# Group norm of the RWKV branch: per-head sums in 16 partitions, gate products and means in the recurrence's tail

**Trace summary.** The page is one execution under the profiler, slowest core; times in us unless marked ns, Lnnn a source line. Parts: engine busy times, 40 slices in busy tenths (PEclk is TensorE's granted clock), DMA queues, the critical chain, the costliest instruction groups (busy, mean ns, idle before and its releaser), DMA issues.

```text
span 3114.2 us, 61464 instructions
## 1 busy us (share of the span) xinstructions
PE 2898.8 (93%) x24496; PEld 2759.2 (89%) x24496; DVE 2035.4 (65%) x3170; ACT 1343.3 (43%) x1897; POOL 167.2 (5%) x288
## 2 busy tenths in 40 slices
PE   1799999999999999998999999889799999999997
PEld 1789898999988888888999999888789999998997
DVE  7877898777567666664446566664676666665445
ACT  1265334333355555553445444223354444443443
POOL 0111012222000000000000000011000000000000
PEclk7899999999999999999999999999899999999999
DMA  9977578899545555554554555400335555554552
GB/s 389 317 241 246 166 239 267 300 301 305 199 151 188 188 189 189 187 190 151 183 183 147 176 159 163 136 3 4 122 136 176 182 182 189 182 182 162 189 187 96
DMA packets 407683, 586.92 MB, mean 188 GB/s; under 512 B 20416, under 2 KB 368704, under 8 KB 390016
## 3 DMA queue, kind: packets, MB, share of 16 engines
q1 hardware_dynamic: 384864, 517.28, 49.7%
q0 software_dynamic: 20480, 67.13, 6.2%
q10 hardware_dynamic: 2208, 0.66, 0.1%
HBM read 582.91 MB, written 2.10 MB: 188 GB/s over the span
## 4 chain that ended last, share of the span: by engine, by line
PE 79%; DVE 11%; DMA 4%; issue 2%; ACT 2%; SPq 0%; DVEq 0%; POOL 0%; POOLq 0%; ACTq 0%
PE bank L465 17%; PE bank L466 17%; PE bank L467 16%; PE bank L472 15%; PE bank L473 8%; PE bank L1198 3%; DMA late_ring<-w_ada_turned_dram 2%; DVE wlo L399 2%; DVE ring L2018 1%; DVE late_ring L2055 1%; DMA ring<-w_ada_turned_dram 1%; ACT whi L388 1%; PE bank L758 1%; DMA ring<-w_in_dram 1%; DVE mats L2626 1%
## 5 line engine op out<-in xcount | busy, mean ns | idle before, releaser
L399 DVE TENSOR_TENSOR wlo<-ring,whi 128x1024 fp32r<-128x1024 f32 x908 | 1086.5, 1220 | 510.8 <-ACT whi L388 509.2
L388 ACT ACTIVATE whi<-ring 128x1024 fp32r<-128x1024 f32 x908 | 940.1, 1052 | 873.9 <-PE bank L467 577.8
L465 PE MATMUL bank<-hx,whi 128*128 128x256 f32 (+3 forms) x2720 | 782.3, 288 | 32.8 <-DVE wlo L399 25.8
L467 PE MATMUL bank<-hx,wlo 128*128 128x256 f32 (+3 forms) x2720 | 774.4, 285 | 0.0
L466 PE MATMUL bank<-hx,whi 128*128 128x256 f32 (+3 forms) x2720 | 773.8, 284 | 0.0
L472 PE MATMUL bank<-hx,whi 128*128 128x512 f32 x2112 | 741.1, 394 | 1.6 <-DVE wlo L399 1.1
L473 PE MATMUL bank<-hx,wlo 128*128 128x256 f32 x2112 | 594.7, 282 | 0.0
L465 PE MATMUL bank<-xs,whi 128*128 128x256 f32 (+1 forms) x1920 | 542.8, 283 | 42.1 <-DVE xs L458 41.4
L465 PEld LDWEIGHTS bank<-hx,whi 128*128 128x128 f32 x2720 | 516.7, 190 | 46.5 <-DVE wlo L399 23.9
L466 PE MATMUL bank<-xs,whi 128*128 128x256 f32 (+1 forms) x1920 | 543.5, 283 | 0.0
L467 PE MATMUL bank<-xs,wlo 128*128 128x256 f32 (+1 forms) x1920 | 540.4, 281 | 0.0
(11 more groups left out here) (323 smaller groups left out, 2576.5 us busy)
## 6 DMA issues: line engine op xcount, KB each, us to landing
ring<-w_in_dram SPq DMA_DIRECT2D x136, 1024.0 KB, 5.9
ring<-w_up_dram SPq DMA_DIRECT2D x88, 1024.0 KB, 5.1
ring<-w_down_dram SPq DMA_DIRECT2D x88, 1024.0 KB, 4.8
ring<-w_gate_up_dram SPq DMA_DIRECT2D x88, 1024.0 KB, 5.1
late_ring<-w_ada_turned_dram POOLq DMA_DIRECT2D x256, 256.0 KB, 4.6
ring<-w_oab_dram SPq DMA_DIRECT2D x32, 1024.0 KB, 5.6
ring<-w_ada_turned_dram SPq DMA_DIRECT2D x28, 1024.0 KB, 7.5
ring<-w_out_dram SPq DMA_DIRECT2D x16, 1024.0 KB, 5.3
```

Source lines behind the costliest of these rows:

```text
L388: nc.scalar.activation(half_of(whi, u, h, n), ring[:, u % PLAN[phase][3], h * n // 2:(h + 1) * n // 2], ACT.Copy)\
L399: nc.vector.tensor_tensor(half_of(wlo, u, h, n), ring[:, u % PLAN[phase][3], h * n // 2:(h + 1) * n // 2], half_of(whi, u, h, n).bitcast(F ...
L465: nc.tensor.matmul(out_ap, a[0], b[0], start=start, stop=False, **kw)
L467: return nc.tensor.matmul(out_ap, a[1], b[0], start=False, stop=stop, **kw)
```

**Old kernel.**

- median of three runs: 3112.95 us
- profiled execution: 3115.91 us, span 3114.2 us
- granted TensorE clock over the span: 0.973
- TensorE busy: 2898.8 us (93%)
- VectorE busy: 2035.4 us (65%)
- ScalarE busy: 1343.3 us (43%)
- share of the chain that ended last: PE 79%, DVE 11%, DMA 4%

**Reference program.**

```python
y = rwkv7_scan(r_h, jnp.exp(log_w).reshape(hs), k_h, v_h, -kk, kk * a_h)
mean = jnp.mean(y, axis=-1, keepdims=True)                    # over the 64 channels of a head
var = jnp.mean(jnp.square(y - mean), axis=-1, keepdims=True)
y = (y - mean) * lax.rsqrt(var + GN_EPS)
y = y.reshape(bsz, seq_len, RWKV_W) * ln_x_w.astype(f32) + ln_x_b.astype(f32)
bonus = jnp.sum(r_h * k_h * r_k.astype(f32), axis=-1, keepdims=True) * v_h
y = y + bonus.reshape(bsz, seq_len, RWKV_W)
return (y * g.astype(f32)).astype(zr.dtype)                   # g = sigmoid(gd) @ g_up
...
mix = jnp.concatenate([y_conv, y_rwkv], axis=-1) @ w_out      # 2048 x 2048
h = h + rmsnorm_2(mix, g_post_mix)
```

**Patch.** Mean, variance and everything behind them are computed for the last 258 tokens alone (`MIX_AT:NT`), those that the projection reads. The sums of squares of all eight tiles are gathered in 16 partitions, one a head, by products with a selecting matrix; one root and one reciprocal over 16 partitions follow, and sixteen products with a broadcast column of the identity spread the result over the 64 partitions of each head. The gate's products of all tiles and the means of six tiles are issued between the steps of the recurrence's last group; the gate is copied to SBUF. Only unit 0 of the projection's weights is split ahead of it; scale, shift, bonus and gate of the tiles are done within the first units of the projection, and the second barrier is gone.

```diff
...
@@ -521,6 +521,9 @@
             (2, NT), (2, NT), (2, NT), (2, NT))
         per_head = yconv[0:RH, KW - 1, :]
         blend = yconv[:, KW - 2, :]
+        y_heads = aa[0:RH, 0, 0:NMIX]
+        y_gate = zr[:, KW:2 * KW, MIX_AT:NT]
+        y_tail = zr[:, 0:KW, MIX_AT:NT]
         tiles = work[:, 0:7 * KW * NT].rearrange("p (k t) -> p k t", k=7 * KW)
         R_AT, K_AT, V_AT, A_AT = KW, 2 * KW, 3 * KW, 6 * KW
         B_AT = 5 * KW
@@ -1461,29 +1464,54 @@
                     carried(h)
                 if more:
                     bonus(n)
+            gup = ring[:, 3, 0:2 * W].rearrange("p (k n) -> p k n", k=2)
+
+            def gates(js):
+                for j in js:
+                    if j >= 3:
+                        pe.wait_ge(centred, j - 2)
+                    products(bank[:, j % 3, 0:NMIX], [(gup[:, k, j * P:(j + 1) * P], gd[:, k, MIX_AT:NT]) for k in range(2)])\
+                        .then_inc(gate_tiles, 1)
+
+            def means(js, at=0):
+                for j in js:
+                    pe.wait_ge(gate_copied, j + 1)
+                    nc.tensor.matmul(bank[:, at + j % 3, 0:NMIX], const("heads"), y_tail[:, j, :], start=True, stop=True)\
+                        .then_inc(mean_raw, 1)
+
             h = NG - 1
             after(h)
             um(h)
+            pe.wait_ge(gate_landed, 32)
+            gates(range(3))
             qt(h)
             r2(h)
+            pe.wait_ge(y_read, NG - 1)
+            means(range(3))
             sums(h)
-            for n in range(3):
-                hop(h, n)
+            gates(range(3, 6))
+            hop(h, 0)
+            means(range(3, 6))
+            hop(h, 1)
+            gates(range(6, KW))
+            hop(h, 2)
             carried(h)
             phase_end(pe, 16)
 
 
-            for j in range(KW):
-                nc.tensor.matmul(bank[:, j, 0:NT], const("heads"), zr[:, j, :], start=True, stop=True).then_inc(mean_raw, 1)
+            means(range(6, KW), 3)
             for j in range(KW):
                 pe.wait_ge(y_squared, j + 1)
-                nc.tensor.matmul(bank[:, j, 0:NT], const("heads"), kk[:, j, :], start=True, stop=True).then_inc(var_raw, 1)
-            pe.wait_ge(gate_landed, 32)
-            gup = ring[:, 3, 0:2 * W].rearrange("p (k n) -> p k n", k=2)
+                last = nc.tensor.matmul(bank[0:RH, 2, 0:NMIX], pick_heads(j), kk[:, j, MIX_AT:NT], start=j == 0, stop=j == KW - 1)
+            last.then_inc(kk_summed, 1)
+            pe.wait_ge(kk_inverse, 2)
             for j in range(KW):
-                pe.wait_ge(var_read, j + 1)
-                products(bank[:, j, 0:NT], [(gup[:, k, j * P:(j + 1) * P], gd[:, k, :]) for k in range(2)]).then_inc(gate_tiles, 1)
-            phase_end(pe, 17)
+                for e in range(2):
+                    last = nc.tensor.matmul(bank[e * RN:(e + 1) * RN, j, 0:NMIX],
+                                            const("ident")[0:RH, 2 * j + e:2 * j + e + 1].to_broadcast([RH, RN]), y_heads,
+                                            start=True, stop=True)
+                last.then_inc(kk_spread, 1)
+            phase_end(pe, 17, meet=False)
 
 
             def mix(i):
@@ -1493,8 +1521,11 @@
                     for k in range(2):
                         is_split(pe, "mix2", u, k, i)
                         for m in range(KW):
-                            if not first(i) and u == 0 and k == 0:
-                                pe.wait_ge(evac["mix2"], i * KW + (m + 1 - KW))
+                            if u == 0 and k == 0:
+                                if first(i):
+                                    pe.wait_ge(kk_scaled, KW + m + 1)
+                                else:
+                                    pe.wait_ge(evac["mix2"], i * KW + (m + 1 - KW))
                             last = threefold(bank[:, m, 0:NMIX], [x[:, k, m * P:(m + 1) * P] for x in w],
                                              [x[:, u % 2, k * NMIX:(k + 1) * NMIX] for x in (xhi, xlo)], u == 0 and k == 0,
                                              u == 7 and k == 1)
@@ -1899,24 +1930,38 @@
                     copy_y(h)
                 copy_w1(g, 3)
                 copy_w1(g, 4)
+                if not more:
+                    act.wait_ge(bonus_ready, NG - 1)
+                    nc.scalar.activation(tiles[:, R_AT:R_AT + KW, 0:META], yM[:, :, 0:META], ACT.Copy)
                 for k in range(4):
                     copy_tokens(g, k)
                 if h:
                     copy_y(h)
+            def copy_gates(js):
+                for j in js:
+                    act.wait_ge(gate_tiles, j + 1)
+                    nc.scalar.activation(y_gate[:, j, :], bank[:, j % 3, 0:NMIX], ACT.Copy).then_inc(gate_copied, 1)
+
+            def square_y(js):
+                for j in js:
+                    act.wait_ge(centred, j + 1)
+                    nc.scalar.activation(kk[:, j, MIX_AT:NT], y_tail[:, j, :], ACT.Square).then_inc(y_squared, 1)
+
             copy_xl(NG - 1)
             copy_um(NG - 1)
-            nc.scalar.activation(tiles[:, R_AT:R_AT + KW, 0:META], yM[:, :, 0:META], ACT.Copy)
+            copy_gates(range(3))
+            square_y(range(3))
+            copy_gates(range(3, 6))
+            square_y(range(3, 6))
+            copy_gates(range(6, KW))
             copy_y(NG - 1)
             phase_end(act, 16)
-            ahead(round_unit, "conv2", 3, True)
-
-            for j in range(KW):
-                act.wait_ge(centred, j + 1)
-                nc.scalar.activation(kk[:, j, :], zr[:, j, :], ACT.Square).then_inc(y_squared, 1)
-            for j in range(KW):
-                act.wait_ge(var_raw, j + 1)
-                nc.scalar.activation(zr[:, KW + j, :], bank[:, j, 0:NT], ACT.Sqrt, scale=1.0 / RN, bias=epsc[:, 1:2]).then_inc(var_read, 1)
-            phase_end(act, 17)
+            round_half("mix2", 0, 0, 0)
+            square_y(range(6, KW))
+            act.wait_ge(kk_summed, 2)
+            nc.scalar.activation(y_heads, bank[0:RH, 2, 0:NMIX], ACT.Sqrt, scale=1.0 / RN, bias=epsc[0:RH, 1:2]).then_inc(kk_rooted, 1)
+            round_half("mix2", 0, 0, 1)
+            phase_end(act, 17, meet=False)
 
             def mix(i, last):
 
@@ -1925,7 +1970,10 @@
                 if first(i):
                     for u in range(2):
                         round_x("mix2", u, i, src(u))
+                    round_unit("mix2", 1, 0)
                 for u in range(2, 8):
+                    if first(i) and u >= 4:
+                        act.wait_ge(y_normed, 2 * (u - 4) + 2)
                     round_x("mix2", u, i, src(u))
                     round_unit("mix2", u, i)
                     if last and u == 4:
@@ -2743,45 +2791,60 @@
                 add_g(g, 4)
                 if more:
                     take_bonus(n)
+            def centre(js, at=0):
+                for j in js:
+                    dve.wait_ge(mean_raw, j + 1)
+                    nc.vector.scalar_tensor_tensor(y_tail[:, j, :], bank[:, at + j % 3, 0:NMIX], -1.0 / RN, y_tail[:, j, :],
+                                                   ALU.mult, ALU.add).then_inc(centred, 1)
+
+            def gate_y(js):
+                for n in range(js.start, js.stop + 1):
+                    if n < js.stop:
+                        dve.wait_ge(kk_scaled, KW + n + 1)
+                        step.wait()
+                        ins = nc.vector.scalar_tensor_tensor(y_tail[:, n, :], y_tail[:, n, :], param("ln_b", n), lw[:, n, MIX_AT:NT],
+                                                             ALU.add, ALU.add)
+                    else:
+                        step.wait()
+                    if n > js.start:
+                        nc.vector.tensor_tensor(y_tail[:, n - 1, :], y_tail[:, n - 1, :], y_gate[:, n - 1, :], ALU.mult)\
+                            .then_inc(y_normed, 1)
+                    if n < js.stop:
+                        step.mark(ins)
+
             h = NG - 1
             take_qt(h)
             take_r2(h)
-            for n in range(3):
+            centre(range(3))
+            take_hop(h, 0)
+            centre(range(3, 6))
+            for n in range(1, 3):
                 take_hop(h, n)
             phase_end(dve, 16)
-            ahead(rest_unit, "conv2", 3, True)
-
-
-            for j in range(KW):
-                dve.wait_ge(mean_raw, j + 1)
-                nc.vector.scalar_tensor_tensor(zr[:, j, :], bank[:, j, 0:NT], -1.0 / RN, zr[:, j, :], ALU.mult, ALU.add)\
-                    .then_inc(centred, 1)
-            dve.wait_ge(centred, KW)
-            for at in range(KW + 3):
-                step.wait()
-                if at < KW:
-                    dve.wait_ge(var_read, at + 1)
-                    last = nc.vector.reciprocal(zr[:, KW + at, :], zr[:, KW + at, :])
-                j = at - 1
-                if 0 <= j < KW:
```

(34 more changed lines are left out.)

**Estimate beforehand.** Ahead of the projection, weight splitting and then VectorE were taken as the bound, from 2212 us TensorE. 37.4 - 8.5 (longer tail) - 14.5 (new chain) = 14.4 us gained, so 3098.5 us, range 3091 to 3107 us.

**Outcome.** New time over old: 0.9952, so close to no change.

The changed kernel takes 3096.69 us (median of five runs, 3093.69 to 3101.03), the kernel before 3112.95 us (five runs). The ratio is 0.9952, with a 95% interval from 0.9941 to 0.9963: 14.9 us gained, between 11.5 and 18.4 (the two medians alone lie 16.3 us apart). The profiled execution's span is 3099.4 us (before 3114.2 us).

A forecast was written before the change was run, and what follows sets the result against it.

The forecast's parts named there:

- The chain runs through the splitting of weights, then through VectorE's reciprocals: Between recurrence output's last read and projection's first product, 37.4 us: TensorE not the bound; eight full-tile reciprocals take 14.8 us.
- The tail grows by 7 to 9 us, say 8.5: Recurrence's tail: 7.2 us of gate products and 3.0 us of means moved in, partly filling TensorE's waits.
- 12.5 to 16 us, say 14.5, behind the tail: New chain from the tail's end to the projection: drain, means, summing products, table load, root, reciprocal, spreading products.
- The table load of 1.3 us: Behind the tail, between summing products and root: counted as 1.3 us of the new chain.
- The spreading products: Behind the reciprocal: sixteen products of about 0.43 us each, 6.9 us, or 3.5 us if both halves of a tile overlap.
- VectorE's late gating could starve the projection: Strongest adverse case: 16 late operations, about 7 us, and unit 1's rounding starve it some 8 us; with tail effects, 3118 us.
- What is won ahead of 2212 us reaches the end: From the projection's first product at 2212 us TensorE is the bound, so time gained earlier should reach the kernel's end.

**Why the prediction was right, and where its terms were off.**

The prediction was 3098.5 us, with a gain of 14.4 us; the kernel gained 14.9 us by the ratio (11.5 to 18.4), with medians of 3096.69 us against 3112.95 us.

**Main cause.** Between the end of the recurrence's tail and the projection's first product VectorE's queue was the bound. It stood in the chain with the rests of the weights (4.63 us), and from the first reciprocal on it was busy for 23.7 of the 25 us ahead of that product. Chain and busy time of the kernel before:

```profile
2176.26 4.63 DVE wlo L399 x4
...
2186.07 1.86 DVE work L2764
...
2187.00:2212.00 25.00, 6.66 (x30) 5.19 (x29) 23.74 (x35) 2.93 (x9) 0.00 (x0) 0.74 0.34 127
```

The change empties this queue, and the distance falls from 37.4 to 13.7 us; 8.5 us are given back in a longer tail. Undone one at a time in the changed kernel, three parts each cost time in the trace: eight full-tile roots and reciprocals in place of one each, 4.9 us (3101.4 us in all); shift and gate of the tiles ahead of the projection, 7.0 us (3102.5 us); two units of weights split ahead of the last centring, 3.8 us (3102.1 us). About 1 us of the last figure is a lower clock in the spreading products. The fourth part, gate products and means in the tail, was a loss as it stands: put back behind the tail, the kernel took 3091.3 us, 5.4 us less than the changed one. These shares don't add up to 14.7 us (4.9 + 7.0 + 3.8 - 5.8 = 9.9), as each was taken out with the others in place; the rest (the barrier, 258 in place of 272 tokens, and what the clock differs from one execution to the next) was not taken apart. Put alone into the kernel before, the per-head sums gained 9.1 us by the medians and 5.2 us in the trace, so that their share is known to some 4 us only.

**"The chain runs through the splitting of weights, then through VectorE's reciprocals" was right.** The three undone parts are all items of VectorE's queue, and each came back in the chain. The Trainium skill says in "VectorE: DVE Perf Modes", section "Why `tensor_reduce` can't reduce along partition axis", that each of the 128 partition lanes is a pipeline of its own. The trace agrees: the reciprocal took 1753 ns for 16 partitions by 258 columns and 1853 ns for 128 by 272, so only the number of instructions was saved.

**"The tail grows by 7 to 9 us, say 8.5" was right:** 20.0 us against 11.5 us. The forecast came from TensorE's 10.0 busy us of 13.6: 10.2 us of work (10.6 in the trace) into a stretch with few gaps mostly lengthens it. What wasn't drawn from this is that such a move gains nothing: the same work behind the tail also fills a wait, that for root and reciprocal, and costs 5.0 us there.

**"12.5 to 16 us, say 14.5, behind the tail" held (13.7 us), but by two errors that cancel in part.** The terms add up to 15.9 us with the sixteen spreading products one after another, so that 14.5 us takes them at about 5.5. The table load of 1.3 us was put into the sum; it ran at 2184.11 us, while TensorE still summed, and the root began only at 2186.79 us, so it was off the chain. The spreading products were given 6.9 us one after another (0.43 us each; a full float32 product of this width took 0.45 us, 7.16 for sixteen) and 3.5 us if both halves of a tile overlap. They took 6.0 us, and for another reason than the one given: the halves do overlap (3.7 us in each of two kernels where the clock stayed full), but behind the pause of 2.35 us in which TensorE waits for root and reciprocal the granted clock fell to half, 1.2 us into them. The step that failed is the missing clock: no term of the prediction had it. Its cost is 2.3 us in the spreads and 2.3 us in the projection's first pass (48.7 us against 46.4), read against the kernel with the tail's work put back, whose clock was full from there to the end of that pass. The kernel before paid most of the second already (48.3 us, its clock at half for the first 4 us), so that the prediction's difference lacked 2.3 and 0.4 us. With the pause filled by five products whose results are not used, the spreads ran at the full clock and the stretch was 3.0 us shorter in the trace, though the median moved by 0.9 us only (3095.8 us): that the pause brings the clock down is shown for the spreads by one execution.

**"VectorE's late gating could starve the projection" did not happen.** In the changed kernel TensorE was busy for 14.00 of 14.00 us from 2198 to 2212 us, beside 10.85 us of VectorE's work. Done first instead, the same operations made the kernel 5.8 us slower by the medians.

**"What is won ahead of 2212 us reaches the end" was right within what the runs resolve:** the stretch up to the projection's first result is 14.7 us shorter, the span 14.8 us, and the 1.5 us by which the code ahead of it and the 1.4 us by which the code behind it differed cancel by chance.

**What to carry to other kernels.**

Where one engine's queue stands between two stages of matrix products, list all that it holds, not only the costliest operation: what the next stage needs late can be done beside it, and here that was worth at least as much as the seven saved reciprocals (undone, 7.0 against 4.9 us in the trace, 5.8 against 4.7 us by the medians). Work moved into a tail that already has TensorE busy for three quarters of the time mostly lengthens the tail; better here was the place where TensorE waited for other engines, and there the clock stayed full. Price a short chain of small products at both clock levels.

**What the runs showed of the hardware.**

- A clock at half can stay there while TensorE works without a gap. With two units of weights split ahead of the last centring, the spreads (16 rows by 64 columns of the array) ran for 7.14 us back to back at a clock of 0.50 from start to end; in the changed kernel they ran for their last 4.8 us at 0.50, and the projection's full-size products had the clock back about 5 us after their start. With the pause filled the spreads ran at 1.00, and the clock still fell at about 2192.6 us, half a microsecond into the projection's products; from 2186 to 2192 us TensorE had been busy for 5.85 of 6 us. In the Trainium skill, "TensorE: Matmul & The Clock Gate", Part 1, the clock is at one of two levels, 1.2 or 2.4 GHz, by how busy the engine has been; the trace agrees on the two levels (0.50 and 1.00).
- The granted clock can fall at different moments in kernels that share their code up to there: in the kernel before right behind the tail (0.50 from 2176 to 2178 us), with the per-head sums alone put into that kernel already inside it (the last products of the tail took 1.99 us instead of 1.16), with the tail's work put back not at all. Each of these is one profiled execution, so 2 to 3 us of a stretch in one trace may be the clock's and not the kernel's (an estimate from the first pass, 46.4 to 48.7 us, and the spreads, 6.0 to 7.1 us where the clock fell, in the table's kernels).
- Two float32 products of 16 rows into different halves of the array's columns overlap: sixteen of them by 258 columns took 3.7 us at the full clock, where sixteen full-size float32 products of this width, one after another, took 7.16 us.
